# Casting the input-projection weights on chip, through one staging buffer, instead of by DMA through DRAM

## The chip, the cores and the metric

The kernel runs as one program on the 8 cores of one Trainium2 chip. Each core takes one prompt of 2048 tokens and 16 of the 128 decode samples; the cores exchange nothing. A time is device microseconds of the slowest core. A profile is one execution, taken on the slowest core (core 0 here).

## The reference, cut to what matters

One decoder layer. For every token row `x` of width 1024:

```
mod  = silu(c) @ w_ada + b_ada                       # six vectors of 1024 per batch entry
hn   = rmsnorm(x) * (1 + scale1) + shift1
z    = hn @ w_in                                     # w_in: 1024 x 2568 -> q, k, v, o, 8 gates, u
h    = mLSTM(q, k, v, gates) ; p = pool_mixer(u)     # running maximum over tokens in the mLSTM
x    = x + gate1 * rmsnorm(concat(h, p) @ w_out)
x    = x + gate2 * rmsnorm(relu(hn2 @ w_up)^2 @ w_down)
```

All weights arrive in float32; the kernel multiplies in bfloat16.

## The kernel before, in words

The 2048 tokens are worked in four tiles of 512. Tile 0 also carries the 16 decode samples. There are five instruction streams (PE, ACT, DVE, POOL and SP), each of them in program order: the code calls `P.op(engine, ...)` and `P.dma(queue, ...)` and a small class adds the semaphore waits from the names in `reads` and `writes`. Nothing reorders a stream, so whatever waits holds everything behind it on its engine. DMAs are issued from SP (most) and from POOL (the casting ones).

Before tile 0, `do_mod(t)` for t = 0 to 3 (lines 288 to 340) loads 2 MB of `w_ada` into one of three 16 KB-per-partition slots, multiplies on PE (line 308), adds the bias on DVE (line 311) and writes the result to `modT`.

Weights reach the matmuls as bfloat16 blocks. POOL issues DMAs that read a float32 weight in DRAM and write it to a DRAM scratch tensor in bfloat16: `w_in` in two pieces (lines 343 and 344), then `w_pool` (351), then, by `cast` on line 349, `w_out`, two halves of `w_up` and two halves of `w_down`. The `cast` DMAs wait for the fourth `w_ada` load (the name `adaload3`). `load_block(b)` (line 227, on SP) then brings a block from the scratch tensor to a slot: `w_in` is blocks 0 (q, k), 1 (v, o) and 2 (gates, u).

Tile 0 starts with loads of `x` on SP (line 581), the norm (`prenorm`: squares on ACT at lines 414 and 417, scaling on DVE at 425, transposes on PE at 433) and the products with blocks 0, 1 and 2 (`fm_group`, line 469, and `tm_group`, line 480). In block 1 ACT writes exp(-o) to `tmpA` or `tmpB` (line 621), DVE takes the reciprocal (625) and POOL multiplies it into `GO` (626); the next `tmpA` has to wait until POOL has read the one before. In block 2 the gates go through two scans on DVE (646, 653); their result goes to DRAM and comes back broadcast to all partitions as `mubc` (SP, lines 659 and 661), which the mixer needs first on line 711. `arena` is a 32 KB-per-partition buffer that holds the sample work of tile 0 and, later, the MLP's hidden layer.

At the end of tiles 0 to 2 the three `w_in` blocks for the next tile are loaded again from scratch.

Of the kernel before, what the change touches and what calls it, by code (L numbers as in the profile page):

```python
# [8 lines left out]
AF = mybir.ActivationFunctionType  # L9
ALU = mybir.AluOpType  # L10
# [11 lines left out]
NSLOT = 3  # L22


class Prog:
# [71 lines left out]
    def emit(self):  # L97
# [17 lines left out]
        with nc.allow_non_contiguous_dma(reason="small strided state/param transfers"), nc.Block() as block:  # L115
# [21 lines left out]
WBLOCKS = [("w_in", 0, 1024, 8), ("w_in", 1024, 1024, 8), ("w_in", 2048, 520, 8),  # L137
           ("w_out", 0, 1024, 8),
           ("w_up", 0, 1024, 8), ("w_up", 1024, 1024, 8), ("w_up", 2048, 1024, 8), ("w_up", 3072, 1024, 8),
           ("w_down", 0, 256, 32), ("w_down", 256, 256, 32), ("w_down", 512, 256, 32), ("w_down", 768, 256, 32)]  # L140


def build_nc(stop=99):
# [8 lines left out]
    W = {"w_in": dt_in("w_in", [D, 2568]), "w_out": dt_in("w_out", [D, D]),  # L152
         "w_up": dt_in("w_up", [D, 4 * D]), "w_down": dt_in("w_down", [4 * D, D])}
# [7 lines left out]
    WB = {"w_in": nc.dram_tensor("wb_in", [D, 2568], BF16, kind="Internal").ap(),  # L161
          "w_out": nc.dram_tensor("wb_out", [D, D], BF16, kind="Internal").ap(),
          "w_up": nc.dram_tensor("wb_up", [D, 4 * D], BF16, kind="Internal").ap(),
          "w_down": nc.dram_tensor("wb_dn", [4 * D, D], BF16, kind="Internal").ap()}
    muscr = nc.dram_tensor("muscr", [2, 4, 513], F32, kind="Internal").ap()

    with contextlib.ExitStack() as st:
        P = Prog(nc, st)
# [7 lines left out]
        slots = [sb(f"slot{i}", [128, SLOT], BF16) for i in range(NSLOT)]  # L176
# [10 lines left out]
        GA = [sb("GA1", [128, D]), sb("GA2", [128, D])]  # L187
# [5 lines left out]
        ident = sb("ident", [128, 128]); mbig = sb("mbig", [128, 128]); ghbc = sb("ghbc", [128, 128])  # L193
# [6 lines left out]
        sm4 = sb("sm4", [128, 72])  # L200
# [5 lines left out]
        ar32 = arena[:, :].bitcast(F32)  # L206
# [15 lines left out]
        def load_block(b):  # L222
# [5 lines left out]
                  slot=f"wl{s}", reads=CASTNAME[b], writes=[f"slot{s}"])  # L228
            return view, f"slot{s}"

        P.op("pool", lambda e: e.memset(ident[:, :], 1.0), writes=["ident"])
        P.op("pool", lambda e: e.affine_select(out=ident[:, :], in_=ident[:, :], pattern=[[-1, 128]],
                                               compare_op=ALU.is_equal, fill=0.0, base=0, channel_multiplier=1),
# [30 lines left out]
              slot="c3", writes=["pscol"])  # L264

        NM = NS + 1
        call = ar32[0:NM, 0:1024]; sil = ar32[0:NM, 1024:2048]
        sel16_t = sb("sel16_t", [NM, 128]); siluT_t = sb("siluT_t", [128, 8, NM])
        modt = [htok[0:NM, :]] * 2; badab = [abc[0:NM, :, :].rearrange("p h c -> p (h c)")] * 2; gvb = [tmpB[0:NM, 0:512]] * 2
        sel16 = sel16_t[:, :]  # L270
        siluT = siluT_t[:, :, :]
        P.dma("sp", lambda e: e.dma_start(out=call, in_=c_all[:, :]), slot="c4", writes=["call"])
        P.op("act", lambda e: e.activation(out=sil, in_=call, func=AF.Exp, scale=-1.0), reads=["call"], writes=["sil"])
        P.op("dve", lambda e: e.tensor_scalar(out=sil, in0=sil, scalar1=1.0, scalar2=None, op0=ALU.add), reads=["sil"], writes=["sil"])
        P.op("dve", lambda e: e.reciprocal(out=sil, in_=sil), reads=["sil"], writes=["sil"])
        P.op("dve", lambda e: e.tensor_tensor(out=sil, in0=sil, in1=call, op=ALU.mult), reads=["sil", "call"], writes=["sil"])
        P.op("pool", lambda e: e.memset(sel16, 1.0), writes=["sel16"])
        P.op("pool", lambda e: e.affine_select(out=sel16, in_=sel16, pattern=[[0, 128]], compare_op=ALU.is_equal,
                                               fill=0.0, base=-NS, channel_multiplier=1), reads=["sel16"], writes=["sel16"])
# [1 line left out]
        def _silT(e):  # L281
            for k in range(8):
                ins = e.transpose(out=bk[:, k * NM:(k + 1) * NM], in_=sil[:, k * 128:(k + 1) * 128], identity=ident[0:NM, 0:NM])
            return ins
        P.op("pe", _silT, reads=["sil", "ident"], writes=[bkn])
        P.op("dve", lambda e: e.tensor_copy(out=siluT, in_=bk[:, 0:8 * NM].rearrange("p (k m) -> p k m", k=8)),
             reads=[bkn], writes=["siluT"])
        def do_mod(t):
# [51 lines left out]
                    reads=[bk2n], writes=[f"modT{mi}"])  # L340

        stage(1)
        P.dma("pool", lambda e: e.dma_start(out=WB["w_in"][:, 0:2048], in_=W["w_in"][:, 0:2048], max_dma_last_dim=2048), slot="cast_c_in0", writes=["c_in0"])
        P.dma("pool", lambda e: e.dma_start(out=WB["w_in"][:, 2048:2568], in_=W["w_in"][:, 2048:2568], max_dma_last_dim=2048), slot="cast_c_in1", writes=["c_in1"])
        for t in range(4):
            do_mod(t)
        stage(2)
        def cast(name, dst, src):
# [6 lines left out]
        cast("c_up1", WB["w_up"][:, 2048:4096], W["w_up"][:, 2048:4096])  # L355
        cast("c_dn0", two(WB["w_down"])[0:1024, :], two(W["w_down"])[0:1024, :])
        cast("c_dn1", two(WB["w_down"])[1024:2048, :], two(W["w_down"])[1024:2048, :])
        CASTNAME = {0: ["c_in0"], 1: ["c_in0"], 2: ["c_in1"], 3: ["c_out"], 4: ["c_up0"], 5: ["c_up0"], 6: ["c_up1"], 7: ["c_up1"],
                    8: ["c_dn0", "c_dn1"], 9: ["c_dn0", "c_dn1"], 10: ["c_dn0", "c_dn1"], 11: ["c_dn0", "c_dn1"]}


# [103 lines left out]
        def fm_group(c, wv, wn, col0, rhs_hT, rhs_name, K=8, M=128):  # L465
            bk, bkn = nextmm()
            def _mm(e):
                for k in range(K):
                    ins = e.matmul(bk[0:M, 0:c.nt], lhsT=wv[:, k, col0:col0 + M], rhs=rhs_hT[:, k, 0:c.nt],  # L469
                                   start=(k == 0), stop=(k == K - 1))  # L470
                return ins
            P.op("pe", _mm, reads=[wn, rhs_name], writes=[bkn])
            return bk, bkn

        def tm_group(c, j, wv, wn, col0, ncol, lhs_hT, lhs_name, K=8):
            bk, bkn = nextmm()
            Pn = c.Pn
            def _mm(e):
                for k in range(K):
                    ins = e.matmul(bk[0:Pn, 0:ncol], lhsT=lhs_hT[:, k, j * Pn:(j + 1) * Pn], rhs=wv[:, k, col0:col0 + ncol],  # L480
                                   start=(k == 0), stop=(k == K - 1))
                return ins
            P.op("pe", _mm, reads=[wn, lhs_name], writes=[bkn])
            return bk, bkn

        def postnorm_all(c, gi, tag, to_ysb=False):
# [74 lines left out]
                        out=hT[:, k, :], in_=bk[:, :], func=AF.Identity, scale=mG[:, k, NS:NS + 1], bias=mSH[:, k, NS:NS + 1]),  # L561
                        reads=[bkn, "modT0", "modT1"], writes=["hT"])

        SAMPLE_ARENA = ["zs", "hist0", "hist1", "hist2", "hist3", "qTs", "wkTs", "qCs", "abcs", "n0s", "call", "sil"]
        zs = ar32[0:NS, 0:2568]
        hist = ar32[0:NS, 2688:2688 + 26 * 128].rearrange("p (r c) -> p r c", c=128)
        C0s = [ysb[:, i, 0:512].rearrange("p (h e) -> p h e", h=4) for i in range(4)]
# [3 lines left out]
        abcs = ar32[:, 7360:7360 + 64].rearrange("p (b h) -> p b h", h=4)  # L571
        n0s = ar32[0:NS, 7680:7680 + 512]

        pref = None
        for i in range(NTILE):
            par = i % 2
            cp = mkctx("p", i)
# [11 lines left out]
            for c in ctxs:  # L589
                if c.kind == "p":  # L590
                    for m in range(8):
                        bk, bkn = fm_group(c, wv, wn, m * 128, c.hT, c.hname)
                        if m < 4:
                            P.op("act", lambda e, m=m, bk=bk: e.activation(out=qT[:, m, :], in_=bk[:, :], func=AF.Copy),  # L594
                                 reads=[bkn], writes=["qT"])
                        else:
                            P.op("act", lambda e, m=m, bk=bk: e.activation(out=kT[:, m - 4, :], in_=bk[:, :], func=AF.Copy,
                                                                           scale=128.0 ** -0.5),
                                 reads=[bkn], writes=["kT"])
                    for j in range(4):  # L600
                        bk, bkn = tm_group(c, j, wv, wn, 512, 512, c.hT, c.hname)
                        P.op("dve", lambda e, j=j, bk=bk: e.tensor_scalar(out=ktok[:, j, :], in0=bk[:, :], scalar1=128.0 ** -0.5,
                                                                          scalar2=None, op0=ALU.mult),
                             reads=[bkn], writes=["ktok"])
                else:
                    for half in range(2):
                        bk, bkn = tm_group(c, 0, wv, wn, half * 512, 512, c.hT, c.hname)
                        P.op("act", lambda e, half=half, bk=bk: e.activation(out=zs[:, half * 512:(half + 1) * 512],
                                                                             in_=bk[0:NS, :], func=AF.Copy),
                             reads=[bkn], writes=["zs", "call", "sil"])  # L610
            wv, wn = pref[1] if pref else load_block(1)
            for c in ctxs:
                if c.kind == "p":
# [16 lines left out]
                else:  # L630
                    for half in range(2):
                        bk, bkn = tm_group(c, 0, wv, wn, half * 512, 512, c.hT, c.hname)
                        P.op("act", lambda e, half=half, bk=bk: e.activation(out=zs[:, 1024 + half * 512:1024 + (half + 1) * 512],
                                                                             in_=bk[0:NS, :], func=AF.Copy),
                             reads=[bkn], writes=["zs", "call", "sil"])
            wv, wn = pref[2] if pref else load_block(2)
            igb = fgb = None
            for c in ctxs:
# [41 lines left out]
                else:  # L680
                    bk, bkn = tm_group(c, 0, wv, wn, 8, 512, c.hT, c.hname)
                    P.op("act", lambda e, bk=bk: e.activation(out=zs[:, 2048:2560], in_=bk[0:NS, :], func=AF.Copy),
                         reads=[bkn], writes=["zs", "call", "sil"])
                    bk, bkn = tm_group(c, 0, wv, wn, 0, 8, c.hT, c.hname)
                    P.op("act", lambda e, bk=bk: e.activation(out=zs[:, 2560:2568], in_=bk[0:NS, 0:8], func=AF.Copy),
                         reads=[bkn], writes=["zs", "call", "sil"])

            stage(4 + 10 * i)
            y3b = ysb[:, 3, :].bitcast(BF16)
# [103 lines left out]
            def post_b(j):  # L793
                htj, htn = htok2[j % 2]
                bk, bkn = nextmm()
                def _htr(e):
                    for h in range(4):
# [4 lines left out]
                                                   in_=bk[:, :].rearrange("p (h c) -> p h c", h=4), func=AF.Copy),  # L802
                     reads=[bkn], writes=["hT"])

            pre(0)
            pre(1)
            num(0); upd(0); post_a(0)
# [331 lines left out]
```

How the kernel before makes its waits and increments, by code:

```python
        def run(engine, name):  # L105
            for (fn, waits, inc) in self.streams[name]:
                for (sem, val) in waits:
                    engine.wait_ge(sem, val)
                ins = fn(engine)
                ins.then_inc(inc[0], inc[1])
            if name == "sp":
                for (sem, val) in final_waits:
                    engine.wait_ge(sem, val)
```

## Time and profile before

| | us |
|---|---|
| median of 2 runs | 1716.58 (1701.42 and 1731.73) |
| profiled execution | 1705.11 |
| its span on core 0 (cores: 1653.5 to 1703.6) | 1703.6 |
| PE busy with matmuls | 1061.5 |
| DMA queue of POOL (software) | 24.27 MB |
| DMA queue of SP (hardware) | 159.43 MB |

A row of the timeline gives start and duration in us, engine, line, operation, what it writes and reads, and in brackets how long the engine had been idle and what ended that. The chain of waits is the work that ended last, followed back. A row of DMA issues gives the size and the time from issue to landing. SPq and POOLq are the queues of SP and POOL.

### The profile page before, as it was taken

To read this page: it belongs to the slowest core of one execution; us is meant where nothing else is said; L and a number is where in the kernel's file an instruction comes from. 1 tells how busy PE (TensorE), PEld (TensorE's weight loads), DVE (VectorE), ACT (ScalarE), POOL (GpSimd) and SP (SyncE) were. 2 spreads that over 40 slices of the span, in tenths; PEclk is the share of its full clock that TensorE was granted. 3 is DMA by queue.
4 is the path that set the end of the run, shared out by engine and by line. 5 is a ranking of instruction groups with operands and counts; after the bars stand their busy time and mean duration, and the time that the engine had idled before them with its cause. 6 is when DMAs were issued, how large, how long until landed. Compare 5 with 4: busy or idle time off the path is not lost.

```text
span 1703.6 us, 17882 instructions; the slowest of 8 cores (1653.5 to 1703.6 us)
## 1 busy us (share of the span) xinstructions
PE 1061.5 (62%) x5708; PEld 599.1 (35%) x5708; DVE 492.4 (29%) x860; ACT 414.9 (24%) x931; POOL 193.7 (11%) x206
## 2 busy tenths in 40 slices
PE   3326432249496698997524899852489984224995
PEld 0003211137121342783211458421145842112475
DVE  2002221535522311004652210364221046403102
ACT  0003001300022221213334331333433132304312
POOL 3010010110000121000221120022011002200300
PEclk9667766555587788898757899975689997556998
DMA  9999999614345223623501254350125440062351
GB/s 144 151 140 156 109 105 121 68 53 127 119 151 157 95 101 128 172 100 126 173 0 50 99 149 149 124 173 0 50 100 148 149 124 26 1 129 76 110 138 50
DMA packets 163657, 184.83 MB, mean 108 GB/s; under 512 B 4332, under 2 KB 115980, under 8 KB 163040
## 3 DMA queue, kind: packets, MB, share of 16 engines
q1 hardware_dynamic: 138352, 159.43, 32.0%
q0 software_dynamic: 25216, 24.27, 14.9%
q8 instruction: 49, 0.80, 0.2%
q14 instruction: 40, 0.33, 0.1%
HBM read 194.91 MB, written 37.63 MB: 137 GB/s over the span
## 4 chain that ended last, share of the span: by engine, by line
PE 47%; DVE 14%; issue 14%; ACT 9%; another core or an unknown queue 6%; DMA 5%; POOL 4%; DVEq 1%; ACTq 0%; SPq 0%; POOLq 0%
PE mm L480 20%; PE mm L469 18%; PE mm L308 3%; PE mm L1017 2%; PE stp L1012 2%; ACT abc L718 2%; DMA slot<-wb_out 1%; ACT junk L492 1%; ACT junk L489 1%; DVE Cst L752 1%; DMA mubc<-muscr 1%; DVE tmpA L711 1%; POOL tmpB L830 1%; DVE tmpB L625 1%
## 5 line engine op out<-in xcount | busy, mean ns | idle before, releaser
L469 PE MATMUL mm<-hT,slot 128*128 128x512 bf16 (+1 forms) x1472 | 354.2, 406 | 34.4 <-ACT qT L594 19.9
L480 PE MATMUL mm<-slot,arena 128*128 128x256 bf16 x2048 | 227.9, 275 | 11.4 <-ACT junk L532 4.8
L469 PEld LDWEIGHTS mm<-hT,slot 128*128 128x128 bf16 (+1 forms) x1472 | 149.4, 103 | 233.1 <-issue 82.2
L480 PEld LDWEIGHTS mm<-slot,arena 128*128 128x128 bf16 x2048 | 201.2, 99 | 39.5 <-issue 15.1
L480 PE MATMUL mm<-slot,hT 128*128 128x512 bf16 x640 | 149.8, 398 | 30.2 <-DMA slot<-wb_out 28.0
L308 PE MATMUL mm<-slot,siluT_t 128*17 128x512 f32 x192 | 105.8, 714 | 47.8 <-DMA slot<-w_ada 46.9
L906 POOL TENSOR_TENSOR arena<-tmpB 128x512 bf16<-128x512 f32 x64 | 66.6, 1040 | 576.0 <-ACT tmpB L902 566.3
L495 DVE TENSOR_TENSOR ysb<-ysb,GA 128x1024 f32<-128x1024 f32 x32 | 39.2, 1225 | 271.5 <-ACT junk L492 271.4
L480 PEld LDWEIGHTS mm<-slot,hT 128*128 128x128 bf16 x640 | 64.7, 102 | 115.4 <-issue 47.0
L906 DVE TENSOR_TENSOR arena<-tmpA 128x512 bf16<-128x512 f32 x64 | 44.3, 692 | 193.5 <-ACT tmpA L902 193.5
L433 PE MATMUL mm<-ident,ysb 128*128 128x128 f32 x160 | 31.3, 380 | 83.2 <-DVE ysb L425 82.6
L922 ACT ACTIVATE ysb<-mm 128x256 f32<-128x256 f32 x64 | 24.5, 383 | 189.8 <-PE mm L480 189.8
L308 PEld LDWEIGHTS mm<-slot,siluT_t 128*17 128x17 f32 x192 | 20.7, 112 | 125.8 <-issue 125.3
L902 ACT ACTIVATE tmpA<-mm 128x512 f32<-128x512 f32 (+1 forms) x80 | 41.1, 514 | 93.7 <-PE mm L469 92.1
L902 ACT ACTIVATE tmpB<-mm 128x512 f32<-128x512 f32 (+1 forms) x80 | 41.1, 514 | 83.4 <-PE mm L469 77.3
L433 PEld LDWEIGHTS mm<-ident,ysb 128*128 128x128 f32 x160 | 29.4, 206 | 85.7 <-issue 85.6
L311 DVE TENSOR_TENSOR htok<-mm,abc 17x512 f32<-17x512 f32 x12 | 8.1, 678 | 153.1 <-PE mm L308 133.8
L626 POOL TENSOR_TENSOR GO<-tmpA,ghbc 128x512 bf16<-128x512 f32 x8 | 10.1, 1268 | 361.1 <-DVE tmpA L625 262.0
L480 PE MATMUL mm<-slot,hT_s 128*16 128x512 bf16 (+1 forms) x64 | 14.7, 385 | 44.9 <-ACT tmpA L621 44.9
L414 ACT ACTIVATE junk<-xt 128x512 bf16<-128x512 f32 x20 | 12.6, 628 | 122.1 <-DMA xt<-x_p 116.3
L847 PE MATMUL mm<-kT,wpool_b 128*128 128x512 bf16 x16 | 9.5, 594 | 48.1 <-DVE kT L837 35.1
L884 ACT ACTIVATE ysb<-mm 128x512 f32<-128x512 f32 x32 | 19.1, 597 | 79.5 <-PE mm L480 79.5
(295 smaller groups left out, 1185.2 us busy)
## 6 DMA issues: line engine op xcount, KB each, us to landing
slot<-wb_up SPq DMA_DIRECT2D x16, 2048.0 KB, 16.5
slot<-wb_dn SPq DMA_DIRECT2D x16, 2048.0 KB, 10.3
slot<-w_ada SPq DMA_DIRECT2D x12, 2048.0 KB, 11.4
slot<-wb_in SPq DMA_DIRECT2D x8, 2048.0 KB, 9.1
xt<-x_p SPq DMA_DIRECT2D x16, 512.0 KB, 8.4
wb_up<-w_up POOLq DMA_DIRECT2D x2, 4096.0 KB, 131.6
wb_dn<-w_down POOLq DMA_DIRECT2D x2, 4096.0 KB, 126.8
slot<-wb_out SPq DMA_DIRECT2D x4, 2048.0 KB, 14.6
```

Source lines behind the costliest of these rows:

```text
L308: ins = e.matmul(bk[0:NM, :], lhsT=siluT[:, k, :], rhs=wv[:, k, :], start=(k == 0), stop=(k == 7))
L433: ins = e.transpose(out=bk[:, j * 128:(j + 1) * 128], in_=c.ysb(j)[:, k * 128:(k + 1) * 128], identity=ident[:, :])
L469: ins = e.matmul(bk[0:M, 0:c.nt], lhsT=wv[:, k, col0:col0 + M], rhs=rhs_hT[:, k, 0:c.nt], start=(k == 0), stop=(k == K - 1))
L480: ins = e.matmul(bk[0:Pn, 0:ncol], lhsT=lhs_hT[:, k, j * Pn:(j + 1) * Pn], rhs=wv[:, k, col0:col0 + ncol], start=(k == 0), stop=(k == K - 1))
L495: P.op("dve", lambda e, j=j: e.tensor_tensor(out=c.ysb(j), in0=c.ysb(j), in1=c.GA[gi][0:Pn, :], op=ALU.mult), reads=[c.yname(j), c.ganame[ ...
L718: P.op("act", lambda e, h=h: e.activation(out=abc[:, h, :], in_=mubc[:, h, 1 + c0:1 + c0 + 128], func=AF.Exp, scale=-1.0, bias=mubc[:, h, ...
L884: P.op("act", lambda e, c=c, j=j, half=half, bk=bk: e.activation(out=c.ysb(j)[:, half * 512:(half + 1) * 512], in_=bk[0:c.Pn, :], func=AF. ...
L902: P.op("act", lambda e, c=c, bk=bk, rt=rt: e.activation(out=rt[:, 0:c.nt], in_=bk[:, 0:c.nt], func=AF.Relu), reads=[bkn], writes=[rn])
L906: P.op(eng, lambda e, c=c, fb=fb, m=m, rt=rt: e.tensor_tensor(out=c.fT[:, fb * 8 + m, 0:c.nt], in0=rt[:, 0:c.nt], in1=rt[:, 0:c.nt], op=AL ...
L922: P.op("act", lambda e, c=c, j=j, cb=cb, bk=bk: e.activation(out=c.ysb(j)[:, cb * 256:(cb + 1) * 256], in_=bk[0:c.Pn, 0:256], func=AF.Copy ...
L1012: ins = e.matmul(stp[:, h * NS + b:h * NS + b + 1], lhsT=Cb[:, h, :], rhs=qTs[:, h, b:b + 1], start=True, stop=True)
L1017: P.op("pe", lambda e, selb=selb, bkv=bkv: e.matmul(bkv[:, :], lhsT=selb, rhs=v, start=True, stop=True), reads=["ident", "zs"], writes=[bkvn])
```

## The change: what it does

The two casting DMAs of `w_in` on POOL are gone. A new function loads a block of `w_in` as float32 from SP into `arena` (4 MB for blocks 0 and 1, 2.1 MB for block 2), lets ACT, DVE and POOL each convert a part of it (3272, 3272 and 1648 of 8192 elements per partition) straight into the block's slot, and stores the slot to the DRAM scratch tensor from SP, for the later tiles. The three blocks go through the one staging buffer (`wstage`) one after the other, ahead of tile 0's loads of `x`. The conditioning vectors, which were in `arena`, move to `GA`; a DVE memset of one column is added per tile.

```diff
+        def load_block_cast(b):
+            s = wl["n"] % NSLOT
...
+            stg = ar32[:, 0:n]
+            P.dma("sp", lambda e: e.dma_start(out=stg.rearrange("p (k n) -> p k n", k=K),
+                                              in_=W[src][:, c0:c0 + ncol].rearrange("(k p) n -> p k n", p=128)),
+                  slot="wstg", writes=["wstage", f"slot{s}"])
+            flat = slots[s][:, 0:n]
+            a1 = (n * 2 // 5) // 8 * 8
+            a2 = 2 * a1
+            names = [f"slot{s}", f"slot{s}b", f"slot{s}c"]
+            P.op("act", lambda e: e.activation(out=flat[:, 0:a1], in_=stg[:, 0:a1], func=AF.Copy), reads=["wstage"], writes=[names[0]])
+            P.op("dve", lambda e: e.tensor_copy(out=flat[:, a1:a2], in_=stg[:, a1:a2]), reads=["wstage"], writes=[names[1]])
+            P.op("pool", lambda e: e.tensor_copy(out=flat[:, a2:n], in_=stg[:, a2:n]), reads=["wstage"], writes=[names[2]])
...
+            P.dma("sp", lambda e: e.dma_start(out=WB[src][:, c0:c0 + ncol].rearrange("(k p) n -> p k n", p=128), in_=view),
+                  slot=f"wbst{b}", reads=names, writes=[f"wbst{b}"])
+            return view, names
...
         stage(1)
-        P.dma("pool", lambda e: e.dma_start(out=WB["w_in"][:, 0:2048], in_=W["w_in"][:, 0:2048], max_dma_last_dim=2048), slot="cast_c_in0", writes=["c_in0"])
-        P.dma("pool", lambda e: e.dma_start(out=WB["w_in"][:, 2048:2568], in_=W["w_in"][:, 2048:2568], max_dma_last_dim=2048), slot="cast_c_in1", writes=["c_in1"])
         for t in range(4):
             do_mod(t)
...
-        CASTNAME = {0: ["c_in0"], 1: ["c_in0"], 2: ["c_in1"], 3: ["c_out"], 4: ["c_up0"], 5: ["c_up0"], 6: ["c_up1"], 7: ["c_up1"],
+        CASTNAME = {0: ["wbst0"], 1: ["wbst1"], 2: ["wbst2"], 3: ["c_out"], 4: ["c_up0"], 5: ["c_up0"], 6: ["c_up1"], 7: ["c_up1"],
...
-        pref = None
+        pref = [load_block_cast(0), load_block_cast(1), load_block_cast(2)]
         for i in range(NTILE):
```

SP's queue before, from the third `w_ada` load (written to `slot`) to the gates' round trip (`muscr`); `D_` names are DMA semaphores, `S_` names are engines' semaphores:

```order
L295 DMA slot<-w_ada 128x8x512
L298 DMA abc<-b_ada 17x512 [waits D_bad0,S_dve]
L302 DMA tmpB<-g_pre 17x512
L295 DMA slot<-w_ada 128x8x512 [waits D_wl0,S_pe]
L298 DMA abc<-b_ada 17x512 [waits D_bad0,S_dve]
L302 DMA tmpB<-g_pre 17x512 [waits D_tmpB,S_dve]
L581 DMA xt<-x_p 128x1024 x4
L581 DMA xt_s<-x_s 16x1024
L227 DMA slot<-wb_in 128x8x1024 [waits D_cast_c_in0,D_wl1,S_pe]
L227 DMA slot<-wb_in 128x8x1024 [waits D_wl2,S_pe]
L227 DMA slot<-wb_in 128x8x520 [waits D_cast_c_in1,D_wl0,S_pe]
L659 DMA muscr<-Mu 4x513 [waits S_dve]
```

The same stretch of SP's queue in the changed kernel, from the fourth `w_ada` load on:

```order
L316 DMA slot<-w_ada 128x8x512 [waits D_wl0,S_pe]
L319 DMA abc<-b_ada 17x512 [waits D_bad0,S_dve]
L323 DMA tmpB<-g_pre 17x512 [waits D_tmpB,S_dve]
L237 DMA arena<-w_in 128x8x1024 [waits D_wl1,S_pe]
L248 DMA wb_in<-slot 128x8x1024 [waits S_act,S_dve,S_pool]
L237 DMA arena<-w_in 128x8x1024 [waits D_wstg,D_wl2,S_pe]
L248 DMA wb_in<-slot 128x8x1024 [waits S_act,S_dve,S_pool]
L237 DMA arena<-w_in 128x8x520 [waits D_wstg,D_wl0,S_pe]
L248 DMA wb_in<-slot 128x8x520 [waits S_act,S_dve,S_pool]
L600 DMA xt<-x_p 128x1024 x4
L600 DMA xt_s<-x_s 16x1024
L678 DMA muscr<-Mu 4x513 [waits S_dve]
```

The loads of `x` stood ahead of the `w_in` blocks; now three loads and three stores stand ahead of them, and each store waits for ACT, DVE and POOL.

POOL's stream before, from its first DMA to the second `GO` product (rows of pieces by elements, as 1024 rows of 4 pieces of 512):

```order
L343 DMA wb_in<-w_in 1024x4x512
L344 DMA wb_in<-w_in 1024x2x260
L351 DMA wpool_b<-w_pool 128x4x128
L349 DMA wb_out<-w_out 2048x512 [waits D_wl0]
L349 DMA wb_up<-w_up 1024x4x512 x2
L349 DMA wb_dn<-w_down 4096x512 x2
L626 TENSOR_TENSOR GO<-tmpA,ghbc 128x512 [waits S_dve,D_c0]
```

And in the changed kernel:

```order
L370 DMA wpool_b<-w_pool 128x4x128
L368 DMA wb_out<-w_out 2048x512 [waits D_wl0]
L368 DMA wb_up<-w_up 1024x4x512 x2
L368 DMA wb_dn<-w_down 4096x512 x2
L246 CAST slot<-arena 128x1648 [waits D_wstg] x2
L246 CAST slot<-arena 128x832 [waits D_wstg]
L645 TENSOR_TENSOR GO<-tmpA,ghbc 128x512 [waits S_dve,D_c0]
```

POOL's share of the conversions stands behind all five remaining casting DMAs, in the place where the first `GO` product stood.

## Rows read from the trace of the kernel before

**Rows 1.** Page, the span in 40 equal slices: DMA share in tenths.
```profile
DMA  9999999614345223623501254350125440062351
```

**Rows 2.** Chain of waits in order of time: start us, us, what.
```profile
15.89 93.79 another core or an unknown queue
...
116.31 23.33 issue
139.65 1.58 POOL wb_dn L349
141.22 90.45 issue
...
233.28 1.28 POOL GO L626
```

**Rows 3.** Timeline, tile 0, 231 to 286 us.
```profile
231.69 1.57 POOL L349 DMA_DIRECT2D wb_dn<-w_down  x1 [90.47 <-issue]
...
235.38 5.37 PE L480 MATMUL mm<-slot,hT_s 128*16 128x512 bf16 x16 [44.92 <-ACT tmpA L621]
...
245.90 1.27 DVE L646 TENSOR_TENSOR_SCAN negB<-ones,negB,Ug 4x512 f32<-4x512 f32 x1 [2.47 <-ACT Ug L644]
...
248.37 1.27 DVE L653 TENSOR_TENSOR_SCAN Mu<-ones,Mu,Ug 4x512 f32<-4x512 f32 x1
...
285.82 1.72 DVE L711 SCALAR_TENSOR_TENSOR tmpA<-mubc,ucol,mbig 128x128 f32<-128x128 f32 x4 [20.42 <-DMA mubc<-muscr]
```

**Rows 4.** DMA issues, window 60:112: size, us from issue to landing.
```profile
wb_up<-w_up POOLq DMA_DIRECT2D x1, 4096.0 KB, 120.1
...
wb_out<-w_out POOLq DMA_DIRECT2D x1, 2048.0 KB, 86.2
```

**Rows 5.** DMA issues, window 0:20.
```profile
wb_in<-w_in POOLq DMA_DIRECT2D x1, 1040.0 KB, 126.3
```

**Rows 6.** DMA queues (packets, MB, share), windows 38:73 (two rows), 107:143 (two), 196:231.
```profile
q0 software_dynamic: 1850, 1.89, 54.5%
q1 hardware_dynamic: 1518, 3.07, 44.7%
...
q0 software_dynamic: 2437, 1.91, 56.8%
q1 hardware_dynamic: 1991, 4.60, 46.6%
...
q0 software_dynamic: 3768, 3.84, 102.5%
```

**Rows 7.** Timeline, start of the program, 0 to 166 us.
```profile
33.62 0.82 SPq L295 DMA_DIRECT2D slot<-w_ada  x1
...
54.90 1.59 SPq L295 DMA_DIRECT2D slot<-w_ada  x1
...
110.22 1.05 POOL L349 DMA_DIRECT2D wb_out<-w_out  x1 [94.33 <-DMA slot<-w_ada]
...
132.24 0.63 ACT L414 ACTIVATE junk<-xt 128x512 bf16<-128x512 f32 x1 [0.47 <-DMA xt<-x_p]
...
150.62 15.46 PE L469 MATMUL mm<-hT,slot 128*128 128x512 bf16 x64
```

**Rows 8.** Page, DMA issues of the whole span.
```profile
slot<-w_ada SPq DMA_DIRECT2D x12, 2048.0 KB, 11.4
```

**Rows 9.** Timeline, the rows nearest to the new conversions.
```profile
10.25 1.05 ACT L273 ACTIVATE arena<-arena 17x1024 f32<-17x1024 f32 x1
...
134.84 2.74 DVE L425 TENSOR_SCALAR ysb<-xt,sm 128x1024 f32<-128x1024 f32 x4 [0.79 <-ACT sm L405]
...
338.88 1.06 POOL L825 TENSOR_TENSOR tmpA<-uext 128x527 f32<-128x527 f32 x1 [13.71 <-DVE tmpB L842]
```

**Rows 10.** Timeline, tile 1: the same two lines as the last two of group 3.
```profile
823.22 1.27 DVE L653 TENSOR_TENSOR_SCAN Mu<-ones,Mu,Ug 4x512 f32<-4x512 f32 x1
...
833.42 1.72 DVE L711 SCALAR_TENSOR_TENSOR tmpA<-mubc,ucol,mbig 128x128 f32<-128x128 f32 x4 [6.50 <-DMA mubc<-muscr]
```

More of the change, by code:

```diff
@@ L229, in load_block @@
             return view, f"slot{s}"
+        def load_block_cast(b):
+            s = wl["n"] % NSLOT
+            wl["n"] += 1
+            src, c0, ncol, K = WBLOCKS[b]
+            n = K * ncol
+            stg = ar32[:, 0:n]
[9 more added lines that the diff above has]
+            P.op("pool", lambda e: e.tensor_copy(out=flat[:, a2:n], in_=stg[:, a2:n]), reads=["wstage"], writes=[names[2]])
+            view = flat.rearrange("p (k n) -> p k n", k=K)
+            P.dma("sp", lambda e: e.dma_start(out=WB[src][:, c0:c0 + ncol].rearrange("(k p) n -> p k n", p=128), in_=view),
+                  slot=f"wbst{b}", reads=names, writes=[f"wbst{b}"])
+            return view, names
         P.op("pool", lambda e: e.memset(ident[:, :], 1.0), writes=["ident"])
@@ L266, in build_nc @@
         NM = NS + 1
-        call = ar32[0:NM, 0:1024]; sil = ar32[0:NM, 1024:2048]
+        call = GA[0][0:NM, :]; sil = GA[1][0:NM, :]
         sel16_t = sb("sel16_t", [NM, 128]); siluT_t = sb("siluT_t", [128, 8, NM])
@@ L271, in build_nc @@
         siluT = siluT_t[:, :, :]
[L272 to L276, printed above, removed]
+        P.dma("sp", lambda e: e.dma_start(out=call, in_=c_all[:, :]), slot="c4", writes=["GA0"])
+        P.op("act", lambda e: e.activation(out=sil, in_=call, func=AF.Exp, scale=-1.0), reads=["GA0"], writes=["GA1"])
+        P.op("dve", lambda e: e.tensor_scalar(out=sil, in0=sil, scalar1=1.0, scalar2=None, op0=ALU.add), reads=["GA1"], writes=["GA1"])
+        P.op("dve", lambda e: e.reciprocal(out=sil, in_=sil), reads=["GA1"], writes=["GA1"])
+        P.op("dve", lambda e: e.tensor_tensor(out=sil, in0=sil, in1=call, op=ALU.mult), reads=["GA1", "GA0"], writes=["GA1"])
         P.op("pool", lambda e: e.memset(sel16, 1.0), writes=["sel16"])
@@ L284, in _silT @@
             return ins
-        P.op("pe", _silT, reads=["sil", "ident"], writes=[bkn])
+        P.op("pe", _silT, reads=["GA1", "ident"], writes=[bkn])
         P.op("dve", lambda e: e.tensor_copy(out=siluT, in_=bk[:, 0:8 * NM].rearrange("p (k m) -> p k m", k=8)),
@@ L471, in _mm @@
                 return ins
-            P.op("pe", _mm, reads=[wn, rhs_name], writes=[bkn])
+            P.op("pe", _mm, reads=(list(wn) if isinstance(wn, (list, tuple)) else [wn]) + [rhs_name], writes=[bkn])
             return bk, bkn
@@ L482, in _mm @@
                 return ins
-            P.op("pe", _mm, reads=[wn, lhs_name], writes=[bkn])
+            P.op("pe", _mm, reads=(list(wn) if isinstance(wn, (list, tuple)) else [wn]) + [lhs_name], writes=[bkn])
             return bk, bkn
@@ L562, in early_prenorm_b @@
                         reads=[bkn, "modT0", "modT1"], writes=["hT"])
-        SAMPLE_ARENA = ["zs", "hist0", "hist1", "hist2", "hist3", "qTs", "wkTs", "qCs", "abcs", "n0s", "call", "sil"]
+        SAMPLE_ARENA = ["wstage", "zs", "hist0", "hist1", "hist2", "hist3", "qTs", "wkTs", "qCs", "abcs", "n0s", "call", "sil"]
         zs = ar32[0:NS, 0:2568]
@@ L609, in build_nc @@
                                                                              in_=bk[0:NS, :], func=AF.Copy),
-                             reads=[bkn], writes=["zs", "call", "sil"])
+                             reads=[bkn], writes=["zs", "wstage"])
             wv, wn = pref[1] if pref else load_block(1)
@@ L634, in build_nc @@
                                                                              in_=bk[0:NS, :], func=AF.Copy),
-                             reads=[bkn], writes=["zs", "call", "sil"])
+                             reads=[bkn], writes=["zs", "wstage"])
             wv, wn = pref[2] if pref else load_block(2)
@@ L682, in build_nc @@
                     P.op("act", lambda e, bk=bk: e.activation(out=zs[:, 2048:2560], in_=bk[0:NS, :], func=AF.Copy),
-                         reads=[bkn], writes=["zs", "call", "sil"])
+                         reads=[bkn], writes=["zs", "wstage"])
                     bk, bkn = tm_group(c, 0, wv, wn, 0, 8, c.hT, c.hname)
                     P.op("act", lambda e, bk=bk: e.activation(out=zs[:, 2560:2568], in_=bk[0:NS, 0:8], func=AF.Copy),
-                         reads=[bkn], writes=["zs", "call", "sil"])
+                         reads=[bkn], writes=["zs", "wstage"])
             stage(4 + 10 * i)
@@ L803, in post_b @@
                      reads=[bkn], writes=["hT"])
+            P.op("dve", lambda e: e.memset(sm4[:, 71:72], 0.0), reads=[], writes=["ysb3", "ysb3a", "ysb3b", "ysb3c"])
             pre(0)
```

## The prediction, made before the changed kernel ran

> **What bounds the kernel now.** I read the page first: the 16 DMA engines are full for the first seven slices, some 300 us, and never again for so long [rows 1]. So the change lies in a stretch that DMA sets, and what it is worth is read there. The chain of waits shows how: from 16 to 231 us it runs almost wholly through POOL's queue [rows 2]. POOL waits 93.8 us for the fourth `w_ada` load, issues the casting DMAs, and is then held twice with nothing that the profile shows: 23.3 us before the first half of `w_down` and 90.5 us before the second. The timeline shows what that holds: behind the last DMA stands the first `GO` product, so ACT cannot write `tmpA` again and PE stands for 44.9 us [rows 3].
>
> What ends the two holds can be read from landings. The second `w_in` piece was issued at 13.0 and took 126.3, so it landed at 139.3 [rows 5]; the first hold ends at 139.65. The first half of `w_up` was issued at 111.3 and took 120.1, so it landed at 231.4 [rows 4]; the second hold ends at 231.69 [rows 3]. `w_out` had landed at 196.4 [rows 4] and did not end it. POOL can thus have only so much outstanding: by the pieces in POOL's stream, `w_out` has 2048, each half of `w_up` or `w_down` 4096. Three halves, `w_out` and `w_pool` fit (14848); four halves (16384) do not. That bound holds whatever else was queued before.
>
> **What the change removes.** The two `w_in` casts (5.3 MB written, 10.5 MB read) leave POOL's queue. The first `w_ada` loads then have the engines nearly to themselves. The third was issued at 33.6, the fourth at 54.9, and POOL was released at 110.2 [rows 7]. The step between issues shrinks from 21.3 to about 11.4, the time of a 2 MB load over the whole span [rows 8], since one product of 8.5 us and its small steps also fit in it. So the fourth is issued at 45 and lands at 57 (at the latest 55 + 11.4 = 66). The casts start at 57 instead of 110. SP issues the first staged load at about 58, after the last small loads of the conditioning.
>
> **What it adds, first part: POOL.** POOL's share of block 0 stands behind the second half of `w_down`, which still has to wait until `w_out` and the first half of `w_up` have landed, for the piece counts of these are unchanged. When is that? Ahead of it lie 6.4 MB. Beside SP's loads the casting queue moved 1.89 MB in 35 us, 54 GB/s, and alone 3.84 MB in 35 us, 110 GB/s [rows 6]. With the staged load in flight for some 45 us it moves 2.4 MB, the other 4.0 MB take 36 us: 57 + 45 + 36 = 138. That is the lower bound, as a landing waits for the slowest of 16 engines. The upper one is the 120.1 us that the same DMA took before [rows 4]: 177; there 28 us of the `w_in` cast were ahead of it, so I take **155**, between them. With 1.6 for the issue itself [rows 3], POOL converts from 157.
>
> The conversion: ACT did 1024 elements in 1.05 us, DVE in 2.74 / 4, POOL 527 in 1.06 [rows 9]; 3272, 3272 and 1648 elements give 3.4, 2.2 and 3.3, beside one another, so 3.5 with the semaphores for blocks 0 and 1 and 2 for block 2: 9 us in all. Below nothing it cannot be; if DVE and POOL took turns it is 5 more. The moved conditioning buffers and the memset (one column, four times) are nothing; DVE waits for ACT at that place anyway.
>
> **Second part: SP.** SP stands at the store of block 0 until POOL is done, and behind it stand the second and third loads and all of `x`. One buffer makes them serial. From 160 on: store 0 and load 1 (2.1 + 4.2 = 6.3 MB), conversion, store 1 and load 2 (4.2 MB), conversion, store 2 and `x` (3.2 MB), 13.7 MB in all. Until about 340 the casts run beside it, since of their 19 MB some 10.8 are left at 155 and move at about 53 GB/s. SP's queue moved 3.07 MB in 35 us beside them, 88 GB/s, with one load at a time, and 4.60 in 36, 128, when several were queued [rows 6]. Here one or two are queued: I take 100, so 137 us, with ends of 156 and 107.
>
> One rule of the Trainium skill bears on that rate: by "DMA: Bandwidth & Descriptors", section "Queues, rings and completion order", each DMA engine takes turns between queues a packet at a time. The staged rows are twice as long as those of `w_ada` and would by that rule get the larger share; with 128 the sum would be 30 us less. I stay at 100, for the window with 128 held long rows too but had more loads queued.
>
> The last `x` row was ready at 132.2 and the first product with block 0 started at 150.6, so 18.4 from `x` to there [rows 7]. PE starts at 155 + 1.6 + 9 + 137 + 18.4 = 321 instead of 150.6: **+170**.
>
> **What comes back.** POOL is free by then, so the 44.9 us in which PE stood in block 1 [rows 3] go. And the casts are over, so the gates' round trip is not late any more: from the second scan to line 711 it took 37.4 us in tile 0 [rows 3] and 10.2 in tile 1 [rows 10]: 27 less. What follows is unchanged: `w_up` and `w_down` are used hundreds of us later. Sum: 170 - 45 - 27 = **+98**. On the profiled execution's 1705.1 that is **1803 us**. The two runs shown are 1701.4 and 1731.7, and their median, 1716.6, is 11 above the execution that I sum against.
>
> With both ends: POOL at 138 and 128 GB/s gives a start at 274, +51, 1756; POOL at 177 and 88 GB/s gives 362, +139, 1844.
>
> **Rivals.** (1) *POOL is not held*, since less was queued before. Then block 0 is converted when its load lands (4.2 MB at 88 GB/s from 58: 106), the start is 106 + 9 + 137 + 18 = 270, +48: 1753. For it: 6144 pieces fewer. Against it: at 196.4 only the three halves were outstanding and the fourth still waited [rows 3, 4].
>
> (2) *The loads are not slowed by the casts*: POOL at 138, then 13.7 MB at the 184 GB/s of a `w_ada` load in quiet [rows 8], 75 us; the start is 242, +19: 1724, no change. Against it: nothing moved so fast on SP's queue beside casts [rows 6].
>
> (3) *Faster*: both together. The three blocks then are with the engines before POOL's old release: block 0 at 58 + 23, 9 for conversions, 75 for the rest, 18 for the norm: 183, which is 32 later than before, against 72 that come back: -40, 1665. It decides where the last `x` lands before about 205, for there the delay equals the 72. It needs both the hold gone and 130 GB/s or more throughout.
>
> (4) *Worse*: POOL at 177 and SP's queue slower than in any window above, say 70 GB/s: 196 us for the 13.7 MB, a start at 402, +179, 1884. For it: a load waits for its slowest engine, and three loads in series pay that three times. Against it: the casts run out on the way.
>
> **Chances.** Forecast (1756 to 1844) 0.74; rival 1 0.10; rival 2 0.07; rival 3 0.04; rival 4 0.05. A measurement of this kernel tells about 2% (34 us) from no change. The range 1745 to 1850 holds the forecast and most of rival 1. Faster: rival 3, 0.04. Within 2%: rival 2 and a little of the rest, 0.09. Slower: 0.87.
>
> **What will show it.** Right: casts issued at 57 to 66; POOL idle before the second `w_down` half until the first `w_up` half lands (138 to 177), then the first conversion on POOL 2 us later, while ACT's and DVE's ended some 50 us earlier; the squares of `x` on ACT at about 300; line 469 (now 488) first at 274 to 362; the wait of PE in block 1 gone; `mubc` in some 10 us. Wrong: POOL's conversion right after ACT's (rival 1), or `x` before 240 (rivals 2, 3).

## The result and the profile after

The changed kernel takes 1790.6 us against 1703.7 for the kernel before: a ratio of **1.050 [1.046, 1.054]**, slower. The profiled execution took 1784.98 with a span of 1783.4 us (line numbers stand 19 higher than before). The forecast was 1803. Medians count every execution, while ratios leave out those in which a die ran at a lower clock and took longer, so a time and its ratio can differ a little.

The page, slices of 44.6 us, DMA share in tenths:

```profile
DMA  5999995010244452272340145324016541043351
```

Against [rows 1] the full stretch has not grown. Before, DMA was full from the start to 298 us; now the first slice is half full, the next five are full, to 268 us, and the one that ends at 312 is half full again. So the added time is not a longer stretch of full DMA. What differs is what waits behind it.

The chain of waits after the fourth `w_ada` load (start, us, what):

```profile
40.71 10.28 DMA slot<-w_ada
...
59.20 78.75 issue
...
139.54 1.56 POOL slot L246
141.10 53.48 another core or an unknown queue
...
197.96 55.32 another core or an unknown queue
...
271.79 29.93 DMA xt<-x_p
```

This stands in the place of [rows 2]. The hold of 90.5 us before the second half of `w_down` is now one of 78.8, and it stands ahead of the first product instead of inside block 1. "Another core or an unknown queue" is SP's staged load, as the timeline of the same stretch shows (start, us, instruction, wait before it):

```profile
51.55 1.08 POOL L368 DMA_DIRECT2D wb_out<-w_out  x1 [40.29 <-DMA slot<-w_ada]
...
53.00 0.39 SPq L237 DMA_DIRECT2D arena<-w_in  x1
...
87.81 2.93 ACT L244 ACTIVATE slot<-arena 128x3272 bf16<-128x3272 f32 x1 [76.56 <-DMA arena<-w_in]
87.82 1.86 DVE L245 CAST slot<-arena 128x3272 bf16<-128x3272 f32 x1 [23.39 <-DMA arena<-w_in]
137.97 1.57 POOL L368 DMA_DIRECT2D wb_dn<-w_down  x1 [78.76 <-issue]
139.54 1.57 POOL L246 CAST slot<-arena 128x1648 bf16<-128x1648 f32 x1
...
194.68 1.86 DVE L245 CAST slot<-arena 128x3272 bf16<-128x3272 f32 x1 [104.99 <-DMA arena<-w_in]
194.71 3.25 POOL L246 CAST slot<-arena 128x1648 bf16<-128x1648 f32 x1 [53.60 <-DMA arena<-w_in]
...
253.40 1.74 POOL L246 CAST slot<-arena 128x832 bf16<-128x832 f32 x1 [55.44 <-DMA arena<-w_in]
...
301.87 0.63 ACT L433 ACTIVATE junk<-xt 128x512 bf16<-128x512 f32 x1 [0.51 <-DMA xt<-x_p]
...
320.67 16.25 PE L488 MATMUL mm<-hT,slot 128*128 128x512 bf16 x62 [0.33 <-DVE hT_s L480]
...
369.98 1.27 DVE L665 TENSOR_TENSOR_SCAN negB<-ones,negB,Ug 4x512 f32<-4x512 f32 x1 [3.11 <-ACT Ug L663]
372.46 1.27 DVE L672 TENSOR_TENSOR_SCAN Mu<-ones,Mu,Ug 4x512 f32<-4x512 f32 x1
382.71 1.72 DVE L730 SCALAR_TENSOR_TENSOR tmpA<-mubc,ucol,mbig 128x128 f32<-128x128 f32 x4 [6.55 <-DMA mubc<-muscr]
```

The first block lay in the staging buffer at 87.8, and ACT and DVE converted their shares at once. POOL did its 1.57 us of work at 139.5, straight behind the held DMA. The next load, and all of `x`, came after that. In the end the reading of `mubc` (line 730, 711 before) came at 382.7 instead of 285.8 [rows 3].

From there on nothing changes. Means over the eight cores: line 711/730 at 281.2 before and 372.4 after (+91.2), the first load of the sample states at 359.7 and 453.0 (+93.3), the span 1682.6 and 1776.4 (+93.8). The slowest core lost only 79.8 (1703.6 to 1783.4): in the profiled execution before, it was core 0, 21 above the mean, and after it is core 4, 7 above it.

### The profile page after: what moved, and what is told of

It reads as the page before. It is cut to its first block, busy times and chain, and to the rows that moved or that the text cites. A ratio compares the mean times of both kernels' runs of the same rounds, so it can differ in the third digit from the quotient of the medians.

```text
span 1783.4 us, 17863 instructions; the slowest of 8 cores (1766.2 to 1783.4 us)
## 1 busy us (share of the span) xinstructions
PE 1035.9 (58%) x5653; PEld 594.5 (33%) x5708; DVE 491.2 (28%) x867; ACT 422.4 (24%) x934; POOL 195.8 (11%) x207
## 4 chain that ended last, share of the span: by engine, by line
PE 47%; DVE 15%; issue 12%; ACT 9%; another core or an unknown queue 6%; DMA 6%; POOL 3%; SPq 1%; DVEq 1%; ACTq 0%; POOLq 0%
PE mm L499 20%; PE mm L488 18%; PE mm L329 3%; PE mm L1037 2%; DMA xt<-x_p 2%; PE stp L1032 2%; ACT abc L737 1%; DVE Cst L771 1%; ACT junk L511 1%; ACT junk L508 1%; DMA slot<-wb_out 1%; DMA slot<-w_ada 1%; DVE tmpA L730 1%; POOL tmpB L850 1%
## 5 line engine op out<-in xcount | busy, mean ns | idle before, releaser
L488 PE MATMUL mm<-hT,slot 128*128 128x512 bf16 (+1 forms) x1434 | 342.0, 400 | 30.7 <-ACT qT L613 19.9
L329 PE MATMUL mm<-slot,siluT_t 128*17 128x512 f32 x192 | 100.2, 682 | 3.6 <-DMA slot<-w_ada 2.7
L244 ACT ACTIVATE slot<-arena 128x3272 bf16<-128x3272 f32 (+1 forms) x3 | 7.5, 2484 | 236.2 <-DMA arena<-w_in 236.2
L245 DVE CAST slot<-arena 128x3272 bf16<-128x3272 f32 (+1 forms) x3 | 4.8, 1585 | 185.2 <-DMA arena<-w_in 185.2
```

The costliest lines, as they stand in the source:

```text
L329: ins = e.matmul(bk[0:NM, :], lhsT=siluT[:, k, :], rhs=wv[:, k, :], start=(k == 0), stop=(k == 7))
```

## The experiments

The theory: the change pays two prices of like size. POOL is held at its DMA queue with its conversion behind it, and the casts share the DMA engines with SP's serial loads. The rival: the loads beside the casts are the whole price, and the hold is hidden in it. Each ratio is to the kernel before. Times "at line 711" are means over eight cores, 281.2 before and 372.4 after.

**e1: only the hold taken away.** The last cast goes behind tile 0's pooling, just ahead of the sample mixer (line 868 of the kernel before).

```diff
-        cast("c_dn1", two(WB["w_down"])[1024:2048, :], ...)      # in stage 2
...
                 P.op("pool", ... uext[:, :, 0:16] ...)            # line 868
+            if i == 0:
+                cast("c_dn1", two(WB["w_down"])[1024:2048, :], ...)
```

> The changed kernel, with the second casting DMA of w_down issued by POOL only after tile 0's pooling, so that nothing holds POOL ahead of its share of block 0. Theory (POOL's hold is on the path): all three engines convert block 0 when its load lands, at about 88 instead of 139 us; the later steps keep their lengths beside the casts, so the first product of line 469 starts at about 272 instead of 321 and the time falls by about 49, from 1790 to some 1741 us. Rival (the stretch is bound by DMA bandwidth, whatever the order): the loads only run longer beside the casts, x lands where it landed, at about 300, and the time stays within 15 of 1790.

Measured: 1745.1 us, 1.027 [1.021, 1.034]. The timeline of this kernel:

```profile
89.89 3.24 POOL L246 CAST slot<-arena 128x1648 bf16<-128x1648 f32 x1 [31.19 <-DMA arena<-w_in]
...
142.26 3.25 POOL L246 CAST slot<-arena 128x1648 bf16<-128x1648 f32 x1 [49.13 <-DMA arena<-w_in]
...
186.69 1.74 POOL L246 CAST slot<-arena 128x832 bf16<-128x832 f32 x1 [41.18 <-DMA arena<-w_in]
```

POOL now waits for the load and for nothing else, and converts 50 us earlier. Line 711 comes at 309.2, 63 earlier than in the changed kernel. The hold was on the path, and the rival falls. Of the 63 us some 20 are lost again in the loop over the 16 sample states, beside which the moved cast now runs (78 us instead of 58), and the mean span of the cores falls by 48 (1776.4 to 1728.5), where 49 was expected.

**e2: the hold kept, `x` moved ahead of it.** SP issues `x` right behind the first staged load, and the norm stands between the conversions of blocks 0 and 1, since the squares on ACT would otherwise stand behind ACT's conversions of blocks 1 and 2 (ACT and DVE are in order too, which the prediction did not say).

```diff
-def load_block_cast(b):
+def load_block_cast(b, mid=lambda: None):
...
+            mid()                                   # behind the staged load
...
-        pref = [load_block_cast(0), load_block_cast(1), load_block_cast(2)]
...
+                b0 = load_block_cast(0, load_x)
...                                                  # the norm of tile 0
+                pref = [b0, load_block_cast(1), load_block_cast(2)]
```

> The changed kernel, with tile 0's loads of x issued on SP right behind the load of block 0 and the norm's instructions put between the conversions of blocks 0 and 1; POOL's hold stays. Theory (the series on SP is the path): the 47 us for x leave the series; PE can begin block 0 early, but ACT empties its results only after its conversion of block 2, which ends at about 262 instead of 255, because x delays the casts and so the hold a little; the gates' scan comes at about 311 instead of 370, the time falls by about 55 to some 1735 us. Rival (bandwidth): x takes from the casts and the staged loads what it gives back, block 2 lands at about 290 and only the 18 us of the norm go: 1770.

Measured: 1730.6 us, 1.021 [1.017, 1.025]. The timeline:

```profile
144.23 1.57 POOL L369 DMA_DIRECT2D wb_dn<-w_down  x1 [84.28 <-issue]
145.80 1.57 POOL L247 CAST slot<-arena 128x1648 bf16<-128x1648 f32 x1
147.72 6.74 PE L489 MATMUL mm<-hT,slot 128*128 128x512 bf16 x24 [39.26 <-POOL slot L247]
...
273.40 1.59 ACT L245 ACTIVATE slot<-arena 128x1664 bf16<-128x1664 f32 x1 [69.97 <-DMA arena<-w_in]
```

PE starts as early as before and then waits for blocks 1 and 2, whose conversions (200.5 and 273.4) still come one after another behind the hold. Block 2's conversion on ACT ended at 275 and not at the expected 262, so `x` took some of its time back from the series. Line 711 is at 313.6. So `x` and its norm behind the loads cost 59 us, and without that the slow series is enough to keep this version slower.

**e3: all remaining casts behind the loads.** As e1, and the other four `cast(...)` lines stand behind `pref = [...]`, so that POOL converts all three blocks before it issues a cast.

> The changed kernel, with all casting DMAs but the second of w_down issued by POOL behind its three conversions, and that one after tile 0's pooling: neither a hold nor casts beside the staged loads. Theory: the staged transfers run at the 184 GB/s of an undisturbed load, block 0 is there at 77, x at about 162, line 469 starts at about 180 instead of 321; the casts now run beside the gates' round trip, which takes some 25 more again; the time falls by about 115 to some 1675 us. Rival (the casts' traffic only moves and the later stages wait for it): w_out or w_up is late and the gain is no more than the 49 of the hold, 1741.

Measured: 1669.4 us, 0.982 [0.977, 0.987]. The timeline of this kernel:

```profile
70.97 3.23 POOL L246 CAST slot<-arena 128x1648 bf16<-128x1648 f32 x1 [59.72 <-DMA arena<-w_in]
...
100.41 3.25 POOL L246 CAST slot<-arena 128x1648 bf16<-128x1648 f32 x1 [26.21 <-DMA arena<-w_in]
...
122.97 1.74 POOL L246 CAST slot<-arena 128x832 bf16<-128x832 f32 x1 [19.31 <-DMA arena<-w_in]
124.66 1.08 POOL L368 DMA_DIRECT2D wb_out<-w_out  x1
```

The conversions are 29 and 23 us apart, where in the changed kernel they were 55 and 59. The first scan comes 88 us earlier than in e1, and that is what the casts beside the loads cost. At line 711, 237.5, 72 of them are left, since the casts now run beside the gates' round trip (27 us from the second scan to line 711, 11 in e1). Of the 138 us gained on the changed kernel at the first sample-state load, 120 are left at the last store of `C_s`, the sample states' result: the late cast runs beside that loop, which takes 76 us instead of 58.

**e4: e2 and e3 together.**

> The edits of the two kernels before it together: x right behind the load of block 0, the norm between the first two conversions, the casting DMAs behind the conversions and the last one after tile 0's pooling. Theory: blocks 1 and 2 land at about 121 and 147, ACT begins to empty block 0's results at about 149, the scan comes at about 196 and line 711 at about 233 instead of 383: the time falls by about 150 to some 1640 us, below both kernels. Rival: the casts, which start at 149 and write 14.7 MB at 110 GB/s until about 290, hold w_out or stretch the gates' round trip by more than 25, and the time stays near 1700.

Measured: 0.959 [0.954, 0.963]; its profiled execution took 1622.86. Line 711 is at 185.8, where 233 was expected. The loop of the sample states takes 87 us against 58 before. The chain of waits shows the late cast in it:

```profile
269.49 20.56 DMA ysb<-sC
...
296.75 13.80 DMA C_s<-ysb
```

From 360 to 420 us the kernel before has such a load of 256 KB landed in 3.0 us and such a store in 2.5 (medians of 15 and of 12). So the next kernels put the last cast elsewhere.

**e5, e6: the last cast behind the sample mixer**, in the kernel before (e5) and in e4 (e6).

```diff
+def cast(name, dst, src, after=()):     # reads=["adaload3"] + list(after)
...
                 sample_mixer(P, nc, locals())
+                cast("c_dn1", ..., after=["hT_s"])
```

> The kernel before, with one edit: the second casting DMA of w_down is issued by POOL only after the samples' mixer. Theory (the 44.9 us in which PE stood in block 1 were POOL's hold and nothing else): the gates' scan comes at about 201 instead of 246; their round trip still runs beside casts and keeps its 37 us; the time falls by about 45 to some 1655 us. Rival (the casts end the stretch anyway): the round trip's result arrives with the end of the casts, near 285, as before, and nothing changes: 1700.

Measured: 1674.2 us, 0.985 [0.975, 0.996]: by the ratio a gain of 25 us, where 45 was expected. The timeline of core 6:

```profile
135.33 1.78 POOL L349 DMA_DIRECT2D wb_dn<-w_down  x1 [19.89 <-issue]
183.69 1.27 POOL L625 TENSOR_TENSOR GO<-tmpA,ghbc 128x512 bf16<-128x512 f32 x1 [46.58 <-DVE tmpA L624]
...
199.35 1.27 DVE L645 TENSOR_TENSOR_SCAN negB<-ones,negB,Ug 4x512 f32<-4x512 f32 x1 [4.67 <-ACT Ug L643]
```

The hold before the product, which stood at 233.28 [rows 2], is gone (the shorter one before the first half of `w_down` stays), and the scan comes 44.8 us earlier on the mean. At the first sample-state load the gain is 53; at the first `w_up` load it is 36. The rest is lost in between, where the load of `w_out` took 35.1 us beside the cast; e6 shows the same.

> The kernel with all edits, but with the last casting DMA behind the samples' mixer instead of ahead of it. In that kernel's trace the first loads of the sample states waited 20.6 us and the first store 13.8 us while that cast ran. Theory (contention with that cast): both fall to some 3 to 5, and the time by 15 to 30, to some 1605 us. Rival (it is the first half of w_down, still being cast then): the first wait stays near 20, the second goes, 1615; or the late cast holds w_down up at its first use and nothing is won.

Measured: 1628.9 us, 0.959 [0.954, 0.965], no better than e4 and 24 us above what was expected. The DMA issues of e6 from 330 to 460 us, then of e4 from 355 to 460 (KB each, us to landing):

```profile
slot<-wb_out SPq DMA_DIRECT2D x1, 2048.0 KB, 39.9
```

```profile
slot<-wb_out SPq DMA_DIRECT2D x1, 2048.0 KB, 11.1
```

The sample loop takes 63 us instead of 87 and ends 21 earlier than in e4, but the cast now runs beside the load of `w_out`, for which PE stands; the first `w_up` load comes at 467.6 instead of 464.7. The cast now slows another transfer.

**e7: the size of the bound.** In the changed kernel half of the last cast (2048 pieces) stays in place, and the other half goes behind the sample mixer. If POOL's bound is one of size and not of the number of DMAs, then `w_out` alone (2048) has to land for it, which comes before the first half of `w_up`.

```diff
+        cast("c_dnh", two(WB["w_down"])[1024:1536, :], ...)       # in place
...
+                cast("c_dn1", ...[1536:2048, :], ..., after=["hT_s"])
```

> The changed kernel, with only a half of the second w_down cast (2048 pieces) left in its place on POOL and the other half behind the samples' mixer. Theory (POOL can have only between 14848 and 16383 pieces outstanding): with w_out and three halves 14336 are out, so 2048 more wait until w_out has landed, about 46 us after its issue, at some 98 us, and not until the first half of w_up has, at some 138; POOL converts block 0 at about 100, and the time falls by about 38 to some 1750 us. Rival (a DMA there waits for the first half of w_up, whatever its size): POOL converts at about 139 and the time stays at 1790. Third case (no hold for a smaller DMA): POOL converts when block 0 lands, at about 88, 1745.

Measured: 1762.6 us, 1.038 [1.030, 1.045]. The timeline of core 6, and the landing of `w_out` in its DMA issues:

```profile
55.97 1.08 POOL L368 DMA_DIRECT2D wb_out<-w_out  x1 [44.68 <-DMA slot<-w_ada]
...
109.00 1.04 POOL L368 DMA_DIRECT2D wb_dn<-w_down  x1 [45.36 <-issue]
110.04 1.57 POOL L246 CAST slot<-arena 128x1648 bf16<-128x1648 f32 x1
```

```profile
wb_out<-w_out POOLq DMA_DIRECT2D x1, 2048.0 KB, 52.7
```

55.97 + 52.7 = 108.7, and the hold ended at 109.0. On all eight cores it ended 0.3 to 0.4 us after this landing. The time is 13 above the expected 1750; the mean span of the cores fell by 39, from 1776.4 to 1737.3, against the expected 38. The pieces here are all of one size, so the run shows a bound of size, and not whether it counts pieces or bytes.

**e8, e9: the last cast behind tile 0's second norm**, where no load is waited for: in e4 (e8) and in the kernel before (e9).

```diff
             for c in ctxs:
                 prenorm(c, 1)
+            if i == 0:
+                cast("c_dn1", ..., after=["hT"])
```

> The kernel with all edits, with the last casting DMA moved once more, behind tile 0's second norm, so that it runs beside the products with w_up. Theory (a cast costs what it slows on SP's queue, and here it slows little): against the run with it ahead of the samples the 20 us of their loop come back, and the load of w_out takes 11 us again instead of 40: some 1605 us. Rival (it only meets the next loads): w_up's blocks or the first w_down block come late by as much, and the time stays at about 1625.

Measured: 1604.4 us, **0.944 [0.937, 0.952]**, the best of all, 10% below the change. The timeline and the DMA issues from 370 to 480 us:

```profile
473.41 1.62 POOL L369 DMA_DIRECT2D wb_dn<-w_down  x1 [221.41 <-ACT junk L429]
```

```profile
wb_dn<-w_down POOLq DMA_DIRECT2D x1, 4096.0 KB, 49.3
slot<-wb_out SPq DMA_DIRECT2D x1, 2048.0 KB, 10.1
```

POOL stands for 221 us before this issue and nobody waits for it; `w_out` is quick again, and the cast lands at 523. From the first `w_up` load to the end a core takes 1147.5 us on the mean, against 1149.7 before: the cast costs nothing there that can be seen.

> The kernel before, with the second casting DMA of w_down behind tile 0's second norm. Theory (POOL's hold was 44.9 us of this kernel's time): with nothing given back at w_out's load, where the run with it behind the samples lost some 18 us, the time falls by 45 and the part of the round trip that is less crowded, some 8: 1650 us. Rival: the cast costs as much beside w_up, 1670.

Measured: 1644.2 us, 0.967 [0.961, 0.974]. So without the change, that one moved cast gives 3.3%; the change together with the new order of its loads and casts gives 2.3 points more (e8).

## Why the prediction held, step by step

- **The fourth `w_ada` load and the casts' issue.** Forecast 57, measured 51.6 (load 10.3 us from 40.7).
- **The hold.** Forecast: POOL is held until the first half of `w_up` lands, at 155 (138 to 177), and converts at 157. That DMA was issued at 52.6 and took 85.0; it landed at 137.6, the hold ended at 137.97, and the conversion began at 139.5 (131.3 to 146.5 over the cores). The mechanism is shown by e1, and that it goes by size by e7. The time was 17 too late: I took the middle between the bounds, and the lower one, 138, came out. That is luck in part. The casts started 5 us earlier, and the first load took 34.7 us and not 45 while the casting queue moved 68 GB/s beside it (the first window below), not 54; but alone the queue then needed 50 us where the bound had 36, for 5.34 MB instead of 4.0. The two rows, from the DMA issues at 52 to 53 us and the queues from 88 to 137.6:

```profile
wb_up<-w_up POOLq DMA_DIRECT2D x1, 4096.0 KB, 85.0
```

```profile
q0 software_dynamic: 5239, 5.34, 104.3%
```

- **The conversions.** Forecast 9, measured 1.57 + 3.25 + 1.74 = 6.6.
- **The series on SP.** Forecast 137 us at 100 GB/s (88 to 128). Measured 162.3 from POOL's first conversion to the last `x` row, of which 155.7 were transfers: 88 GB/s, the slow end. This is the step that was mis-sized, by 19. (The prediction let the casts run until about 340; its 10.8 MB at 53 GB/s give 359. They landed at 307, ahead of the scans all the same.)
- **From `x` to the first product.** 18.8 against 18.4.
- **Start.** Forecast 321, measured 320.7. The agreement is luck, misses of 17 that cancel: the hold ended 17 earlier, the series took 19 longer and the conversions 2 less. The core shown is also the latest of the eight: they started between 298.0 and 320.7, on the mean at 310.1 against 147.4 before, 163 later where 170 was forecast.
- **What came back.** Between the start and the first scan 95.3 us before and 49.3 after: 46.0, forecast 45. Second scan to line 711 37.4 before [rows 3] and 10.25 after: 27.2, forecast 27.
- **The end.** Line 711 came 96.9 later on the cores shown (core 0 before, core 4 after), forecast 98, and 91.2 on the mean of the eight. The time is 1785 instead of 1803 since the slowest core before was 21 above the mean and after 7. The rest of a core's time after the sample-state load is 1322.9 before and 1323.4 after on the mean, but 1339 on core 0 before: why that core lost 16 us later on is not settled.

Rival 1 (no hold) falls with the 78.8 us; rivals 2 and 3 with the rate. Rival 3 named what would make it faster: the hold gone and at least 130 GB/s throughout, and then 1665. e3 makes that case by moving the casts, and took 1669. That its number came out is again luck in part: the first product starts at 159 on the mean, where the rival had 183, but the round trip still takes 27 us and the sample loop 18 more. Rival 4 was right on half of the rate: the last two windows below ran at 76 and 69 GB/s, but the first two did not, and POOL was free at 138, not at 177.

Where the rate went wrong shows in the DMA queues of the changed kernel (packets, MB, share of 16 engines; q0 is the casts, q1 SP's queue), over four windows: 54 to 88 us, 141 to 195, 198 to 254 and 255 to 302:

```profile
q0 software_dynamic: 2267, 2.31, 60.7%
q1 hardware_dynamic: 1061, 4.23, 43.3%
...
q0 software_dynamic: 3463, 3.53, 57.5%
q1 hardware_dynamic: 2080, 6.29, 51.4%
...
q0 software_dynamic: 4140, 4.22, 72.0%
q1 hardware_dynamic: 2080, 4.23, 35.5%
...
q0 software_dynamic: 2572, 2.62, 59.3%
q1 hardware_dynamic: 1648, 3.23, 22.9%
```

SP's queue moved 31, 39, 37 and 35 packets a us. In bytes that is 124, 116, 76 and 69 GB/s. The packets became shorter, by the same rows: 4.0 KB on the mean in the first window, 3.0 in the second (a store in 2 KB rows and a load in 4 KB ones), 2.0 in the last two. The rate in packets changes by a quarter, the rate in bytes nearly by half. By the second window's 2080 packets for the 2048 rows of a store and a load, a packet here is one row. I had sized the series by bytes at one rate, and in these windows it goes more nearly by packets.

In its direction that agrees with the rule of the Trainium skill that I had weighed and not followed, "DMA: Bandwidth & Descriptors", section "Queues, rings and completion order": turns go a packet at a time. The page's packet is a group of descriptors, not one row, so the counts above are not its counts. For the first load the rule gave the right answer; for the stores and the last load, whose rows are half as long or less, the same rule gives the lower rate that I had not drawn from it. No run here changes the length of the rows alone, and the windows also differ in what was queued, so the row length as the cause is not shown.

## What to carry to other kernels

Before work is put on an engine that also issues DMAs, count what is outstanding on its queue: an instruction of 1.6 us waited 50 us behind an issue that had no room, and SP's whole queue waited with it. The serial loads through one buffer lost 88 us to the casts beside them (e1 against e3), so here it pays to let what the path waits for go first, and the casts that are used hundreds of us later behind it. A cast that is moved out of one wait has to be followed to what it runs beside next: at the sample loop it cost 18 to 29 us (e1, e3, e4), at `w_out` about as much (e5, e6), and only in the MLP nothing that can be seen.

## What the runs showed of the hardware

- **POOL's DMA queue is bounded in what is outstanding.** Holds of 23.3 and 90.5 us [rows 2], 78.8 after and 45.4 in e7 all ended as an earlier DMA landed whole. 14848 pieces fit: before, the first half of `w_down` was issued by 141.2, and `w_pool` landed only at 144.3 (issued at 15.1, 129.2 us). 16384 do not. A bound in bytes written, between 14.8 MB (these 14848 pieces) and 15.9 (with the second `w_in` piece, whose landing ended the first hold), fits every hold as well; no run tells the two apart.
- **Staged loads in quiet.** In e3, from 75 to 101 us, with no casts:

```profile
q1 hardware_dynamic: 2080, 6.29, 90.8%
...
arena<-w_in SPq DMA_DIRECT2D x1, 4096.0 KB, 25.4
```

6.3 MB with the store ahead of it in 25.5 us is 247 GB/s, against 184 for a `w_ada` load of 2 KB rows [rows 8]. Beside casts the same pair took 53 us (141.2 to 194.7 in the changed kernel).
- **POOL's conversion beside DVE's.** 1648 elements took POOL 1.57 us at 139.5, when DVE was idle, and 3.25 at 194.7, started together with DVE's. DVE took 1.86 us both times, and the 1.7 us that POOL lost are nearly as long: as if POOL had waited until DVE was done. It does not matter here.
